# A down projection that waits for fewer tiles, a per-head gated scaling, and a later load of x

**Profiler page.** How to read it: one execution, slowest core, us unless ns; L and a number is a source line. 1 busy time by engine, 2 the same in 40 slices (tenths; PEclk the granted TensorE clock), 3 DMA queues, 4 the chain that set the end, 5 groups by cost and what they waited for, 6 DMA issues and landing times. The chain is left out here.

```text
span 3280.3 us, 41155 instructions
## 1 busy us (share of the span) xinstructions
PE 3039.5 (93%) x16234; PEld 2491.0 (76%) x16234; DVE 1396.5 (43%) x2121; ACT 817.3 (25%) x1542; POOL 1504.2 (46%) x1019
## 2 busy tenths in 40 slices
PE   7999965999999989999999789987599999998999
PEld 5787854798888878888788556665479888887887
DVE  3113537553333256664152165533347233334564
ACT  3113322232333210031111134443213232331100
POOL 4422324556776633433333046660252677764331
PEclk9999987999999999999999879998899999999999
DMA  4325435312221242222222143317542222224321
GB/s 139 102 73 151 132 113 180 109 62 92 81 74 66 105 167 82 75 62 90 88 74 84 52 113 92 85 40 283 196 157 74 71 81 81 81 68 159 118 82 58
DMA packets 223734, 335.60 MB, mean 102 GB/s; under 512 B 37508, under 2 KB 143336, under 8 KB 223544
## 3 DMA queue, kind: packets, MB, share of 16 engines
q1 hardware_dynamic: 188936, 266.11, 25.3%
q10 hardware_dynamic: 32688, 61.62, 5.2%
q0 software_dynamic: 1920, 5.24, 0.4%
HBM read 239.06 MB, written 85.87 MB: 99 GB/s over the span
## 5 line engine op out<-in xcount | busy, mean ns | idle before, releaser
L2472 POOL TENSOR_TENSOR fprompt_acc<-fprompt_acc,fprompt_prob 128x512 f32<-128x512 f32 (+3 forms) x160 | 152.6, 954 | 60.9 <-ACT fprompt_prob L2658 44.8
L1440 DVE TENSOR_TENSOR g_x<-B_bank,g_x 128x512 f32<-128x512 f32 x180 | 123.6, 690 | 121.5 <-PE B_bank L1231 121.5
L63 POOL TENSOR_TENSOR A_w1h<-A_raw_a,g_one 128x1024 fp32r<-128x1024 f32 (+1 forms) x33 | 75.7, 2293 | 212.7 <-PE A_bank L654 110.5
L1440 DVE TENSOR_TENSOR g_x<-A_bank,g_x 128x512 f32<-128x512 f32 x180 | 123.2, 689 | 92.2 <-PE A_bank L1231 92.2
L652 PE MATMUL A_bank<-A_w,A_xth 128*128 128x512 f32 x360 | 142.5, 396 | 1.5 <-DVE A_wide L759 1.3
L652 PE MATMUL A_bank<-A_w1h,A_xth 128*128 128x512 f32 x360 | 141.3, 392 | 0.0
L654 PE MATMUL A_bank<-A_w,A_xtl 128*128 128x512 f32 x360 | 140.7, 391 | 0.0
L653 PE MATMUL A_bank<-A_w,A_xth 128*128 128x512 f32 x360 | 140.6, 391 | 0.0
L654 PE MATMUL A_bank<-A_w1h,A_xtl 128*128 128x512 f32 x360 | 140.2, 390 | 0.0
L653 PE MATMUL A_bank<-A_w1l,A_xth 128*128 128x512 f32 x360 | 140.1, 389 | 0.0
L2658 ACT ACTIVATE fprompt_prob<-fprompt_scores 128x512 f32<-128x512 f32 (+1 forms) x192 | 88.7, 490 | 145.0 <-PE fprompt_scores L2565 74.6
(11 more groups left out here) (679 smaller groups left out, 9243.2 us busy)
## 6 DMA issues: line engine op xcount, KB each, us to landing
frun_v<-in_cache_v_dram SPq DMA_DIRECT2D x8, 2048.0 KB, 9.3
A_hidden_in<-hidden SPq DMA_DIRECT2D x10, 1152.0 KB, 5.2
B_hidden_in<-hidden SPq DMA_DIRECT2D x10, 1152.0 KB, 5.2
A_raw_b<-in_w_gu_dram SPq DMA_DIRECT2D x11, 1024.0 KB, 5.1
B_raw_b<-in_w_gu_dram SPq DMA_DIRECT2D x11, 1024.0 KB, 5.2
A_raw_a<-in_w_gu_dram SPq DMA_DIRECT2D x10, 1024.0 KB, 5.1
hidden<-A_wide SPq DMA_DIRECT2D x40, 256.0 KB, 2.0
B_raw_a<-in_w_gu_dram SPq DMA_DIRECT2D x10, 1024.0 KB, 5.1
```

What stands on the lines that cost most here:

```text
L63: return pool.tensor_tensor(out, in_, ones, ALU.mult)
L1440: dve.tensor_tensor(xs, self.mem.bank[self.Y_BANKS[u % len(self.Y_BANKS)]][:, :], xs, ALU.add).then_inc(self.added, 1)
L2472: pool.tensor_tensor(to, to, new, ALU.add).then_inc(summed, 1)
```

**Starting point.**

| | before |
|---|---|
| median of three runs | 3289.95 us (3287.76 to 3290.14) |
| profiled execution | 3281.84 us, span 3280.3 us |
| TensorE busy | 3039.5 us, 93% |
| VectorE busy | 1396.5 us, 43% |
| ScalarE busy | 817.3 us, 25% |
| GpSimd busy | 1504.2 us, 46% |
| mean granted TensorE clock | 0.964 |

**Computes.**

```python
def mlstm_mixer(xn, w_in, b_i, b_f, g_head, w_out, c0, n0, m0):
...
    h = h * lax.rsqrt(jnp.mean(h * h, axis=-1, keepdims=True) + EPS)   # per head: 8 heads of 128
    h = h.reshape(bsz, t, A_V_WIDTH) * g_head.astype(f32)
    h = (h * jax.nn.sigmoid(o.astype(f32))).astype(xn.dtype)
    return h @ w_out, c, n, m
...
def swiglu(xn, w_gu, w_down):
    gate, up = jnp.split(xn @ w_gu, [D_FF], axis=-1)
    return (jax.nn.silu(gate) * up) @ w_down
...
        x = x + y
        x = x + swiglu(rms_norm(x, g_ffn[layer]), w_gu[layer], w_down[layer])
```

**Change tried.** The first down round waits at its start only for the low parts of the eight prompt tiles, and for that of the ninth tile when it comes to it; VectorE makes that low part after its additions of the fourth tile. The scaling of a head and the multiplication with the gates become one operation per head, and statistics have a buffer per slot; the second tile is weighed after the low part of the first. The second load of x is issued in the stage of the running streams, behind the loads of that stage.

```diff
-            self.ss, self.rms = s.sb("h_ss", [P, A_H]), s.sb("h_rms", [P, A_H])
+            self.ss, self.rms = s.sb("h_ss", [P, self.SLOTS, A_H]), s.sb("h_rms", [P, self.SLOTS, A_H])
...
+        self.mean(dve, c, t)
+        self.weigh(dve, c, t)
+
+    def mean(self, dve, c, t):
...
         dve.wait_ge(self.square_done, t + 1)
-        c.link(dve.tensor_reduce(self.ss[:, :], self.junk[:, :].rearrange(self.HV, v=A_V), axis=AX.X, op=ALU.add))
-        dve.tensor_scalar(self.ss[:, :], self.ss[:, :], 1.0 / A_V, EPS, ALU.mult, ALU.add).then_inc(self.mean_done, 1)
+        c.link(dve.tensor_reduce(self.ss[:, k], self.junk[:, :].rearrange(self.HV, v=A_V), axis=AX.X, op=ALU.add))
+        dve.tensor_scalar(self.ss[:, k], self.ss[:, k], 1.0 / A_V, EPS, ALU.mult, ALU.add).then_inc(self.mean_done, 1)
+
+    def weigh(self, dve, c, t):
...
         dve.wait_ge(self.root_done, t + 1)
-        c.link(dve.reciprocal(self.rms[:, :], self.rms[:, :]))
-        c.link(dve.tensor_tensor(tile.rearrange(self.HV, v=A_V), tile.rearrange(self.HV, v=A_V), spread(self.rms[:, :], A_V), ALU.mult))
+        c.link(dve.reciprocal(self.rms[:, k], self.rms[:, k]))
         if t >= self.SLOTS:
             dve.wait_ge(self.b_scaled, t - self.SLOTS + 1)
-        dve.tensor_tensor(tile, tile, self.b_in[:, k, :], ALU.mult).then_inc(self.tile_made, 1)
+        for h in range(A_H):
+            cols = slice(h * A_V, (h + 1) * A_V)
+            ins = dve.scalar_tensor_tensor(self.tok[:, k, cols], self.tok[:, k, cols], self.rms[:, k, h:h + 1], self.b_in[:, k, cols], ALU.mult, ALU.mult)
+        ins.then_inc(self.tile_made, 1)
...
+        if self.kind == "mlstm" and t == 0:
+            self.weigh(dve, c, 1)
         self.make(dve, c, t + self.SLOTS)
...
     def start_dve(self, dve, c):
+        if self.kind == "mlstm":
+            self.mean(dve, c, 0)
+            self.weigh(dve, c, 0)
+            self.mean(dve, c, 1)
+            return
...
             pe.wait_ge(self.down_split, groups[-1] + 1)
-            pe.wait_ge(self.hid_low, self.lows_before(groups[-1] + 1))
+            pe.wait_ge(self.hid_low, self.lows_before(groups[-1] + 1) - (r == 0))
             for t in range(NT):
+                if r == 0 and t == NP:
+                    pe.wait_ge(self.hid_low, self.FIRST_ROWS + 1)
...
-        dve.wait_ge(self.hid_high, self.FIRST_ROWS + 1)
-        dve.tensor_tensor(self.first_tail[1], self.first_tail[2], f32(self.first_tail[0]), ALU.subtract).then_inc(self.hid_low, 1)
         for r, groups in enumerate(self.ROUNDS):
...
+                if r == 0 and t == 3:
+                    dve.wait_ge(self.hid_high, self.FIRST_ROWS + 1)
+                    dve.tensor_tensor(self.first_tail[1], self.first_tail[2], f32(self.first_tail[0]), ALU.subtract).then_inc(self.hid_low, 1)
...
-                wait(sp, gate.psum_ready, gate.TILES)
-                for t in range(NT):
-                    sp.dma_start(g.x[:, t, :], g.x_tile(t)).then_inc(g.x_loaded[t], 16)
                 wait(sp, final_s, 16 * (A_PAIRS + 1))
...
                 sp.dma_start(v1[:, :, 0:A_V], qkvo[tile, :, A_V0:A_O0].rearrange("t (h v) -> t h v", v=A_V)).then_inc(v_loaded, 16)
+                for t in range(NT):
+                    sp.dma_start(g.x[:, t, :], g.x_tile(t)).then_inc(g.x_loaded[t], 16)
                 sp.wait_ge(h_done, 1)
```

More of the change, by code:

```diff
@@ L278, in root @@
         act.wait_ge(self.mean_done, t + 1)
-        act.activation(self.rms[:, :], self.ss[:, :], ACT.Sqrt).then_inc(self.root_done, 1)
+        act.activation(self.rms[:, k], self.ss[:, k], ACT.Sqrt).then_inc(self.root_done, 1)
     def high(self, act, t):
@@ L312, in make @@
             return
+        self.mean(dve, c, t)
+        self.weigh(dve, c, t)
+    def mean(self, dve, c, t):
+        if t >= NT:
+            return
+        k = t % self.SLOTS
         if t < self.SLOTS:
```

**Forecast.** It took TensorE (93% busy) to bind the kernel, so its standing still counts: 22 + 10 us won, the projection from 4 gained to 19 lost, giving 3254 to 3277 us. Predicted 3259 us, range 3247 to 3280.

**Effect.** New time over old: 0.9947, so faster.

The changed kernel took 3273.88 us (median of five runs, 3266.18 to 3275.30) against 3289.95 us (five runs, 3287.76 to 3291.11): a ratio of 0.9947, with a 95% interval of 0.9935 to 0.9958.

A forecast was written before the change was run, and what follows sets the result against it.

The forecast's parts named there:

- The first round of the down projection: First down round of each feed-forward: TensorE's whole wait and about 2 us of slow matmuls go, 2 x 11 = 22 us.
- Loading x later: Between the two recurrences: stage begins some 3 us earlier, queries and keys land some 7 us sooner, 10 us won.
- The output projection: Two full-width passes become eight narrow ones and tiles are reordered: anywhere from 4 us gained to 19 us lost.
- this alternation: Output projection: eight narrow operations each let one GpSimd operation in, first and last tile lose about 19 us; slightly less likely than not.
- The reordering: Output projection: the first tile's successor comes forward by 2 to 4 us.
- the dearest case that the prediction allowed: Output projection: alternation also in the seven other tiles, 2.4 us each; 36 us lost against 32 gained, 3294 us.
- the case without the alternation: Output projection: narrow pass itself saves little, reordering brings 2 to 4 us; with 22 + 10 won, down to 3254 us.
- the other case: Output projection with the alternation in first and last tile: 22 + 10 us won, about 19 us lost, 3277 us.

**Why the prediction was right in direction and too low in the middle of its range.**

The measured cause: the change wins about 33 us in two places, no waiting for the ninth tile's low part (22.5 us) and a shorter gap between the recurrences (10.3 us), and loses 16 us in the output projection, where eight narrow VectorE operations in the place of two wide ones each let a whole GpSimd operation go first. With the two wide passes put back into the changed kernel the ratio to the kernel before is 0.9905 instead of 0.9947, and the projection is as long as before (83.1 and 83.4 us to its last transposition, 99.6 us with the narrow operations).

- **The first round of the down projection was forecast to win 22 us in both feed-forwards together, the wait for the ninth tile's low part and the slow matmuls behind it: right.** The traces before and after show 11.4 and 11.1 us, and with this part alone the ratio was 0.9940, about 20 us. The wait of 9.2 us and the slow matmuls behind it both went, in both feed-forwards. VectorE still came late, since GpSimd held up its last product until 1167.55 us, but it made its first five additions in 3.2 us and had caught up by the sixth; the six accumulation banks covered the delay, as the prediction had it.
- **Loading x later was forecast to win 10 us between the recurrences, 3 from an earlier start of the stage and 7 from queries and keys that land sooner: right.** That stretch is 10.3 us shorter: counted from its first store, the loads of the queries are issued 4.3 us earlier (4.76 instead of 9.03 us) and land in 4.0 instead of 9.9 us. With this part alone it was 10.1 us shorter and the whole kernel 4.6 to 12 us (ratio 0.9963 to 0.9986).
- **The output projection was given as 4 us won to 19 us lost, with the loss held a little less likely: the range was right, the choice in it wrong.** The loss of 16.2 us came. It was to come if each narrow operation lets one GpSimd operation in, and this alternation was held slightly less likely than not; the trace shows it for every single one, as long as GpSimd had operations of the weights' split to run. The prediction leaned on a row of the running streams' stage, eight operations of the same kind in 3.96 us beside GpSimd, and took from it that the narrow pass would save little. That row was no such case:

```profile
L2155 DVE SCALAR_TENSOR_TENSOR mrun_arg<-mrun_bb,A_tok,A_low x8: 337/339/1993, 467.2 to 469.1; 128x128 f32<-128x128 f32 x8
...
466.88 1.49 POOL L2040 TENSOR_SCALAR mrun_k<-mrun_qk 128x512 f32<-128x512 f32 x1
468.85 2.13 POOL L2043 TENSOR_TENSOR mrun_wsv<-mrun_v,A_tok 128x1032 f32<-128x1032 f32 x1 [0.48 <-DMA mrun_v<-qkvo]
```

Seven of its eight took 0.34 to 0.47 us, some of them beside a GpSimd operation with a single input tensor (1.49 us); only the eighth, 1.99 us, waited for one with two inputs.

In the output projection's last tile eight narrow operations took 16.83 us beside eight GpSimd operations of the weights' split, against 2.40 + 3.27 us for the two wide passes before. When GpSimd was made to begin that split after the last tile, the same eight took 2.19 us, and TensorE's wait before the tile's transposition fell from 15.57 to 0.67 us. The Trainium skill, page "SBUF — State Buffer", section "SBUF: two separate sides", says that a VectorE operation with two inputs in that memory and a GpSimd operation that reads it exclude each other for a whole instruction; by that rule the narrow pass should be dear only beside GpSimd, and these traces agree, 16.83 us beside it and 2.19 us without. They do not agree for the GpSimd operation with one input tensor in the row above, beside which the VectorE operations lasted 0.47 us, the first, and 0.34 us, the next ones.

- **The reordering was forecast to bring 2 to 4 us: it brought nothing that can be told apart.** With the new order and the wide passes the stretch from the projection's first load to the last transposition is 83.1 us against 83.4 us before. The second tile comes earlier, but TensorE then waits 1.14 us for the last quarter of the weights, whose split stands behind the third tile's gates in GpSimd's order.
- **Not all of the loss is the last tile.** The first addition of the projection to x comes 46.3 us after the stage's first load instead of 42.1 us, so some 4 us are lost in the first three tiles, where the narrow pass took 11.44 and 7.67 us, and the other 12 us at the end. In the middle tiles, with GpSimd idle at that moment, the pass takes 2.19 us instead of 1.23 + 1.23 us, which shortens nothing visible. So the dearest case that the prediction allowed, the alternation in the seven other tiles too and 36 us lost, came about in the third tile only, and there for three of the eight operations.
- **The middle of the forecast, 3259 us, was therefore 15 us low.** It took the case without the alternation. The prediction's own sum for the other case, 22 + 10 won and 19 lost, gave 3277 us, and the 3273.88 us measured lie 3 us below it, since the loss was 16.2 us. The range held because it spanned both cases; which of them would come the prediction had wrong.

**What to carry to other kernels.**

Cutting one wide VectorE pass into many narrow ones multiplies its exposure to GpSimd: before doing so, look in the timeline at what GpSimd runs at that moment, and count one of its operations for each narrow one, if they are operations with two inputs as here. A load that is issued early because its buffer is free can still be too early, if the next stage's first operands stand behind it in the queue and its issue holds up the stage's start. And a wait for all of several parts is worth splitting where the last part, which comes late, is also used last.

**What the runs showed of the hardware that was not expected.**

Eight VectorE operations with no waits between them do not keep their turn against GpSimd. Where GpSimd stood, each took 0.34 us; beside the split of the weights a GpSimd operation of 1.9 to 2.4 us ran for each of them, strictly one for one. The price is one-sided. GpSimd's rounding beside the narrow operations took 1.94 us, against 1.89 to 1.91 us in the run in which it began behind them, while a wide pass had lengthened it to 2.88 us. So GpSimd's split of the weights got faster by the change, 13.1 instead of 15.7 us for the six operations around the first tile and 17.3 instead of 19.1 us for the eight of the second block, while VectorE's passes beside them got 5.7 and 11.2 us longer.
